# Keys permuted on their way out of PSUM and one rescaling of probabilities, in a recurrence-and-attention layer on eight cores

**Profiler page.** One profiled execution on the slowest core, in us unless ns is written; L12 is line 12 of the kernel. 1 busy time (PEld: TensorE's weight loads), 2 busy tenths in 40 slices (PEclk: granted clock), 3 DMA queues, 4 the chain that ended last, 5 costly groups with the idle time before them and its releaser, 6 DMA issues.

```text
span 798.7 us, 11087 instructions; the slowest of 8 cores (785.4 to 798.7 us)
## 1 busy us (share of the span) xinstructions
PE 697.1 (87%) x3284; PEld 523.5 (66%) x3284; DVE 578.6 (72%) x720; ACT 469.1 (59%) x588; POOL 119.1 (15%) x156
## 2 busy tenths in 40 slices
PE   3897869699899899899797899889979999899993
PEld 2575757578687687677676777578779964444441
DVE  3866758786876786785876776878778779776844
ACT  4866736556475465466476375567656766644652
POOL 1012050503203202203214115000000000000001
PEclk9998969798788788799899899899979999999997
DMA  8855976475575576477575583769996989799971
GB/s 260 267 165 200 295 243 187 127 226 179 171 222 194 160 217 209 152 213 234 170 231 199 159 242 122 240 225 267 296 325 198 298 274 328 246 323 337 327 261 26
DMA packets 52874, 180.03 MB, mean 225 GB/s; under 512 B 6096, under 2 KB 6096, under 8 KB 52752
## 3 DMA queue, kind: packets, MB, share of 16 engines
q1 hardware_dynamic: 51280, 174.11, 68.6%
q0 software_dynamic: 1536, 5.21, 2.5%
HBM read 177.73 MB, written 1.57 MB: 224 GB/s over the span
## 4 chain that ended last, share of the span: by engine, by line
PE 48%; DVE 13%; ACT 12%; issue 11%; POOL 8%; DMA 6%; SPq 1%; ACTq 0%; DVEq 0%; POOLq 0%
PE ps L1111 8%; PE ps L1112 7%; ACT w_hl L487 7%; PE ps L1118 6%; POOL lev_k L427 5%; DVE w_hl L715 5%; PE ps L1129 4%; PE ps L1131 4%; PE ps L1130 4%; DMA w_raw<-weights 2%; PE ps L1207 2%; PE ps L1165 2%; PE ps L1164 2%; DMA x_in<-x_feat 2%; DMA spare<-x_tok 2%
## 5 line engine op out<-in xcount | busy, mean ns | idle before, releaser
L715 DVE TENSOR_TENSOR w_hl<-w_raw,w_hl 128x1024 fp32r<-128x1024 f32 (+1 forms) x236 | 289.1, 1246 | 109.0 <-ACT w_hl L487 108.5
L487 ACT ACTIVATE w_hl<-w_raw 128x1024 fp32r<-128x1024 f32 (+1 forms) x236 | 233.4, 1016 | 155.0 <-PE ps L1112 76.8
L1129 PE MATMUL ps<-h_hl,w_hl 128*128 128x512 f32 (+1 forms) x384 | 147.2, 383 | 26.4 <-DVE w_hl L715 26.0
L1130 PE MATMUL ps<-h_hl,w_hl 128*128 128x512 f32 (+1 forms) x384 | 142.0, 370 | 0.0
L1131 PE MATMUL ps<-h_hl,w_hl 128*128 128x512 f32 (+1 forms) x384 | 141.9, 370 | 0.0
L1111 PE MATMUL ps<-w_hl,own_hl 128*128 128x512 f32 x256 | 113.8, 444 | 30.7 <-DVE g_sum L729 20.1
L1112 PE MATMUL ps<-w_hl,own_hl 128*128 128x512 f32 x256 | 109.9, 429 | 0.0
L1129 PEld LDWEIGHTS ps<-h_hl,w_hl 128*128 128x128 f32 x384 | 77.0, 201 | 48.9 <-issue 38.4
L715 DVE TENSOR_TENSOR w_hl<-spare,w_hl 128x1024 fp32r<-128x1024 f32 (+1 forms) x68 | 74.7, 1116 | 25.1 <-ACT w_hl L487 24.9
L487 ACT ACTIVATE w_hl<-spare 128x1024 fp32r<-128x1024 f32 (+1 forms) x68 | 65.1, 972 | 37.1 <-PE ps L1112 16.2
L1111 PEld LDWEIGHTS ps<-w_hl,own_hl 128*128 128x128 f32 x256 | 54.1, 211 | 49.9 <-issue 39.1
(11 more groups left out here) (204 smaller groups left out, 1095.9 us busy)
## 6 DMA issues: line engine op xcount, KB each, us to landing
w_raw<-weights SPq DMA_DIRECT2D x229, 512.0 KB, 5.5
spare<-weights SPq DMA_DIRECT2D x73, 512.0 KB, 9.3
x_in<-x_feat SPq DMA_DIRECT2D x8, 512.0 KB, 14.3
w_raw<-x_tok SPq DMA_DIRECT2D x13, 256.0 KB, 4.3
early<-weights SPq DMA_DIRECT2D x6, 512.0 KB, 6.2
spare<-x_col SPq DMA_DIRECT2D x10, 256.0 KB, 8.3
w_raw<-x_col SPq DMA_DIRECT2D x6, 256.0 KB, 10.1
b_in<-bias POOLq DMA_DIRECT2D x8, 128.0 KB, 3.0
```

The costliest lines, as they stand in the source:

```text
L487: A(w_hl[:, n % RING, 0, 0:width(u)], raw(u), ACT.Copy).then_inc(s["hi_done"], 1)
L715: TT(w_hl[:, b, 1, 0:n], raw(u), w_hl[:, b, 0, 0:n].bitcast(F32), ALU.subtract).then_inc(s["lo_done"], 1)
L1129: MM(out_ps, hi(u, c), h_hl[:, kk, 0, tok], start=kk == 0, stop=False)
L1130: MM(out_ps, hi(u, c), h_hl[:, kk, 1, tok], start=False, stop=False)
```

**Old kernel.**

| | before |
|---|---|
| time, median of 3 runs | 803.44 us (800.74 to 818.85) |
| span of the profiled execution, slowest core | 798.7 us (cores 785.4 to 798.7) |
| TensorE busy (matmuls) | 697.1 us, 87% |
| VectorE busy | 578.6 us, 72% |
| ScalarE busy | 469.1 us, 59% |
| GpSimd busy | 119.1 us, 15% |
| DMA | 180.03 MB, mean 225 GB/s |

**Task.**

```python
h = rms(x) ; u = h @ w_in                     # 512 x 2048 @ 2048 x 13312
oa = rms(hgrn2_bidir(hq, hi, hf_fwd, hf_bwd)) # 8 heads of 128, decays summed in both directions
q, k = rms(nq), rms(nk)                       # per head of 128
s = q @ k.T / sqrt(128) + rpb[h, row_offset, column_offset]
s = where(column inside the 16-wide window, s, -1e30)   # 8 rows x 64 columns
ob = softmax(s) @ nv
ya, yb = (oa * silu(hgate)) @ w_a, (ob * silu(ngate)) @ w_b
x = x + (sigmoid(m_a) * ya + sigmoid(m_b) * yb) @ w_out
x = x + (p @ w_ple) * sigmoid(rms(x) @ w_ple_gate)
```

**Modification.** The own tokens now stand in the same (reversed) direction as the others, so that one regrouping by columns serves all 512. The regrouping moves to the keys: they are read from PSUM in column order when they are scaled, so scores, bias and probabilities are all in column order, and the probabilities are scaled by one instruction, with a 64x512 copy of 1/rms in that order that is made once. The bias arrives in column order with -1e30 already where a key is outside the window, and GpSimd's addition of the mask is gone, with the mask. The scans and the masks of the own tokens change direction.

```diff
-QUERY0 = (32, 24, 8, 0)
+QUERY0 = (0, 8, 24, 32)
...
-    window = dram("window", [OWN, S])
...
-        win = sb("win", [OWN, S])
+        rstd_col = sb("rstd_col", [OWN, S])
...
-        CONSTS = 16 * 5
+        CONSTS = 16 * 4
...
+        def by_column(v):
+
+            return v.rearrange("p (b t c) -> p t b c", t=S // P, c=TILE_W)
...
             def load_bias(h):
                 if h:
                     pool.wait_ge(s["s_biased"], h)
                 pool.dma_start(b_in[:, :], bias[h]).then_inc(s["bias_in"], 16)
-
-            def windowed_bias(h):
-                pool.wait_ge(s["bias_in"], 16 * (h + 1))
-                GT(b_in[:, :], b_in[:, :], win[:, :], ALU.add).then_inc(s["bias_ready"], 1)
...
-                        r = half - 1 + d
+                        r = half - d
...
             load_bias(0)
-            windowed_bias(0)
...
                 if h:
                     load_bias(h)
-                    windowed_bias(h)
...
                 dve.wait_ge(s["rstd_ready"], 1)
+                nc.vector.tensor_copy(rstd_col[:, :].rearrange("p (t b c) -> p t b c", t=S // P, c=TILE_W), by_column(rstd[0:OWN, :]))
                 dve.wait_ge(s["own_scaled"], 1)
...
-                scan(cum_w[:, 0, :], zeros[:, :], sig[:, OTHERS:S], 0.0, ALU.add, ALU.add)
-                scan(cum_w[:, 1, :][:, ::-1], zeros[:, :], sig[:, S + NOTH:][:, ::-1], 0.0, ALU.add, ALU.add)
+                scan(cum_w[:, 0, :][:, ::-1], zeros[:, :], sig[:, OTHERS:S][:, ::-1], 0.0, ALU.add, ALU.add)
+                scan(cum_w[:, 1, :], zeros[:, :], sig[:, S + NOTH:], 0.0, ALU.add, ALU.add)
...
-                TT(k_t[:, :], ps[:, K_BANK, :], rstd[:, :], ALU.mult).then_inc(s["k_scaled"], 1)
+                TT(k_t[:, :].rearrange("p (t b c) -> p t b c", t=S // P, c=TILE_W), by_column(ps[:, K_BANK, :]),
+                   by_column(rstd[:, :]), ALU.mult).then_inc(s["k_scaled"], 1)
...
-                dve.wait_ge(s["bias_ready"], h + 1)
+                dve.wait_ge(s["bias_in"], 16 * (h + 1))
...
-                tiles, rows = S // P, S // GRID_W
-
-                def other_rows(v):
-                    return v[0:OWN, 0:OTHERS].rearrange("p (b t c) -> p t b c", t=tiles, c=TILE_W)
-
-                def own_row(v):
-                    return v[0:OWN, OTHERS:S].rearrange("p (t c) -> p t c", c=TILE_W)
-
-                by_col = prob_col[:, :].rearrange("p (t b c) -> p t b c", b=rows, c=TILE_W)
-                for t in range(tiles):
-                    STT(by_col[:, t, 0:rows - 1, :], other_rows(prob)[:, t], soft[:, 2:3], other_rows(rstd)[:, t], ALU.mult, ALU.mult)
-                STT(by_col[:, ::-1, rows - 1, :], own_row(prob), soft[:, 2:3], own_row(rstd), ALU.mult, ALU.mult).then_inc(s["p_ready"], 1)
+                STT(prob_col[:, :], prob[:, :], soft[:, 2:3], rstd_col[:, :], ALU.mult, ALU.mult).then_inc(s["p_ready"], 1)
...
-            early, late = (key, query) if d == 0 else (query, key)
+            early, late = (query, key) if d == 0 else (key, query)
...
+    table = np.concatenate([na_rpb.reshape(H, -1), np.full((H, 1), NEG, np.float32)], 1)
...
-        order = np.concatenate([seq[:a][::-1], seq[e:][::-1], seq[a:e]])
+        order = np.concatenate([seq[:a][::-1], seq[e:][::-1], seq[a:e][::-1]])
...
-        at = np.arange(S).reshape(S // GRID_W, S // P, TILE_W)
-        by_col = np.concatenate([at[:-1], at[-1:, ::-1]]).transpose(1, 0, 2).reshape(-1)
+        by_col = np.arange(S).reshape(S // GRID_W, S // P, TILE_W).transpose(1, 0, 2).reshape(-1)
...
+        entry = np.where(inside, d_row * (2 * KW - 1) + d_col, (2 * KH - 1) * (2 * KW - 1))[:, by_col]
...
-            "bias": np.ascontiguousarray(na_rpb[:, d_row, d_col]),
-            "window": np.where(inside, 0.0, NEG).astype(np.float32),
+            "bias": np.ascontiguousarray(table[:, entry]),
...
-    blocks = [b[::-1] if c < CORES // 2 else b for c, b in enumerate(blocks)]
+    blocks = [b if c < CORES // 2 else b[::-1] for c, b in enumerate(blocks)]
```

More of the change, by code:

```diff
@@ L328, in build_program @@
             ownk_ready ownk_sum levq_ready levk_ready far_ready inner_done far_done masked pair_sum own_placed far_placed
-            k_squared k_scaled ms_done k_log k_rstd_ready bias_in bias_ready s_done s_scaled s_biased s_max s_exp
+            k_squared k_scaled ms_done k_log k_rstd_ready bias_in s_done s_scaled s_biased s_max s_exp
             s_recip p_ready p_turned p_placed att_hi att_lo mix_hi mix_lo
@@ L404, in _ @@
             GT = nc.gpsimd.tensor_tensor
-            for dst, src in ((ident, identity), (win, window), (pairs, pair_mask), (pen, penalty)):
+            for dst, src in ((ident, identity), (pairs, pair_mask), (pen, penalty)):
                 pool.dma_start(dst[:, :], src).then_inc(s["const_in"], 16)
```

**Forecast.** TensorE was taken as at work mostly, the last chain leaving it around each softmax through VectorE and a weight load. 8 x 0.57 + 7 x 1.1 - 0.7 = 11.6 us; half, 6 us, off 803.4 gave 797 us, range 789 to 803.

**Effect.** Run time went down by 0.88%.

| | before | after |
|---|---|---|
| time, median | 803.32 us (800.74 to 818.85) | 795.23 us (794.12 to 797.32) |
| ratio | 1 | 0.9912, 95% interval 0.9891 to 0.9934 |
| span of the profiled execution, slowest core | 798.7 us | 794.2 us (cores 781.8 to 794.2) |
| TensorE busy | 697.1 us | 692.9 us |
| VectorE busy | 578.6 us | 569.8 us |

The change makes the kernel faster by 0.88 per cent, 7.1 us of 803.3, with 5.3 to 8.8 us as the interval. Here and in the experiments the ratio and its interval are those of the fast runs alone, and the medians are of all, so that the two medians can lie further apart (8.1 us here) or closer than the ratio says. The mean of VectorE's busy time over the eight cores fell from 580.0 to 569.6 us, by 10.3 us.

A forecast was written before the change was run, and what follows sets the result against it.

The forecast's parts named there:

- the chain that ended last: Eight heads ending near 530 us: leaves TensorE once per head around the softmax, through rescaling, VectorE splits and a weight load.
- The rescaling: Probabilities on VectorE in each of eight heads: five instructions, 1.26 us, become one of 0.69 us, saving 0.57 us per head.
- The mask addition: GpSimd, beside a VectorE split: without it VectorE gets back about 1.1 us in each of seven heads.
- Copy: One added 64x512 copy near the start, beside a busy TensorE, estimated at 0.7 us.
- Keys in column order: Permuted read of the keys: same element count, so priced at no change.
- the way to a slower kernel that the prediction named: Key read in runs of 16 takes twice 0.69 us in eight heads, savings fall into load waits: about 809 us.
- The half: Of 11.6 us VectorE saving about half, 6 us, reaches the end; full TensorE stretches and the weight load absorb part.

**Why the prediction was right.**

**The main cause.** VectorE, which has to split every weight unit before TensorE may use it, was held up in each head by two things at nearly the same place, and both are gone. One is GpSimd's addition of the mask: VectorE's instructions beside it took 0.8 us longer, mean over eight cores. With that addition alone taken from the kernel before, the time fell by 0.44 per cent (0.22 to 0.66), 3.5 us, and VectorE's busy time by 7.2 us. The other is the rescaling of the probabilities in five instructions, 1.26 us where nothing ran beside it, now one with 0.67 us to the next split. With a GpSimd addition put back into the changed kernel, 0.36 per cent was left (from 0.79 faster to 0.06 slower), 2.9 us. Together the change gives 0.88 per cent, 7.1 us. That the two parts add up fits the middles of these intervals. For the second part the time of that run alone does not exclude nothing. The whole less the first part is 0.44 per cent, with 0.1 to 0.8 as an estimate of its interval from the two intervals. In the trace the rescaling is the only group of VectorE instructions that fell by more than 0.1 us between the kernel with the addition alone gone and the changed kernel: from 10.1 to 6.0 us per core.

**What bounds the kernel.** The prediction said that the chain that ended last leaves TensorE once per head around the softmax, by way of the rescaling, the splits and a weight load. Once per head was too much: on the slowest core the rescaling was on the chain in five of eight heads, and a weight load of about 6 us followed in two. That the rescaling there would count was right: on the eight cores it was on the chain in four to seven heads before and in none after. The weight loads stayed: nine of them were on the chains of the eight cores before the change and twelve after, so no load was saved, only VectorE's time in front of it.

**The rescaling.** Forecast 0.57 us saved per head; measured 0.59 us (1.26 less 0.67), where nothing ran beside it. The single instruction takes 0.744 us, not the 0.69 of the addition of the same shape from which it was priced.

**The mask addition.** The prediction took from one pair of splits, 2.36 us beside 1.23, that the addition costs VectorE 1.1 us of split in each of seven heads, 7.7 us. Measured were 7.2 us when it alone is taken from the kernel before, and 5.8 us when one is put into the changed kernel. That the first sum is so near is partly luck, as the place and the size of a single collision were both misjudged. In 49 of 56 cases (seven heads, eight cores) the addition ran beside the rescaling and not beside a split, and it cost 0.82 us on average, 5.7 us for the seven, not 1.1 each; the addition of the first head and small changes elsewhere made up for it. On the core of that example, which the forecast was read from, the six collisions from 222 to 516 us cost 0.6, 1.1, 0.9, 0.7, 0.7 and 1.0 us, the first three on splits; no other core had three. Both savings thus lay in one place: the rescaling held VectorE for 15.3 us per core before and 6.0 us after, 9.3 of the 10.3 us that VectorE saved in all.

The Trainium skill says in "SBUF — State Buffer", section "SBUF: two separate sides", that GpSimd and a VectorE operation with two SBUF inputs share a pair of ports under an exclusive lock, so that one blocks the other fully. The traces agree: splits and rescalings, which have two SBUF inputs, were stretched, and in a kernel with four GpSimd additions per head a VectorE operation that reads PSUM and one SBUF tile stayed at 0.67 us beside them.

**What was added.** Copy forecast at 0.7 us, measured 0.42. Keys in column order forecast at no change, measured 678 ns before and after; so the way to a slower kernel that the prediction named, a key read of twice the time, did not exist.

**The sum and its share.** Forecast 11.6 us of VectorE, of which half, 6 us, would reach the end. VectorE's busy time fell by 10.3 us, the time by 7.1 us (5.3 to 8.8). The half was a guess without a working behind it, and the traces bear it out in size: over seven heads VectorE lost 8.0 us, and TensorE's idle time, at equal busy time, 4.3 us. The rest of the time's fall, some 2 to 3 us, I can't place: the spread between cores (781.8 to 794.2 us) is larger than it.

**Why not in full.** TensorE is busy for about 87 per cent of the span, and where it has several units in hand a late split delays nothing; that this is what absorbs the rest is argued, not shown by a run. Against the kernel before, per us of VectorE time in the seven heads TensorE's idle time moved by 0.5 to 0.8 us for the kernels with less VectorE time (4.3 of 8.0, 2.9 of 4.8, 2.8 of 3.5, 2.3 of 3.4) and by 0.3 for the one with 5.9 us more. Against the changed kernel the same points give 0.3 to 0.4 for the three kernels with 4.5, 4.6 and 13.9 us more, so they do not show that the share changes in this range. It does change behind it: with the rescaling made five times, 20.8 us more than in the changed kernel, TensorE was idle for 11.3 us longer although it was also busy for 15.0 us longer, and it waited some 10 us for the late probabilities.

**What to carry to other kernels.**

A GpSimd operation on two SBUF tiles has a price even if nobody waits for it: look in the timeline for VectorE instructions that run beside it and take longer than others of their shape, and take the mean of all such pairs on several cores, not the first. Here a small saving on an engine that feeds the busiest one was worth 0.3 to 0.8 of itself, as the busiest had work in hand at most times; a late result that it needed in order cost nearly in full. To compare kernels whose TensorE got different clocks, set its idle time against its busy time.

**What the runs showed of the hardware.**

- The contention goes both ways, and VectorE can hold GpSimd off for several instructions: with four additions per head, an addition that takes 1.28 us took 8.57 us while VectorE ran six splits nearly without a gap. That is more than a wait for one instruction's end. It happened in the kernel before too, once in 56: 8.05 us on core 0, and no VectorE instruction was stretched by it.
- The contention is not confined to two tiles as inputs: VectorE's floor of the forget gates, one tile of 128x512 with two columns as scalars, took up to 1.50 us beside an addition, and 0.54 us without one.
- Reading PSUM in runs of 16 elements with a stride of 64, beside an SBUF operand read the same way, costs VectorE nothing: 678 ns for 128x512 either way.
- In the profiled execution of the kernel before, two of the eight cores had a granted clock of 0.78 to 0.83 from 180 to 360 us; after the change all eight had 0.74 to 0.81 from 60 to 240 us and were at 0.91 or more behind that. The runs do not lay this on the change: in 16 of the 17 executions of the kernel before in another measurement, the mean of every core was 0.91 to 0.92, much as in the changed kernel. 15 us more of TensorE busy time cost 6 us of the stretch.
